# Hybrid decoder step on eight cores: the window mask moves from a matmul into a fused VectorE instruction, sample states become the stationary operand

## What was changed

The mask matmuls of prompt attention go. One VectorE instruction per head (tensor_tensor_reduce) reads the scores in PSUM, adds the mask, scales by -1/8, writes the result back over the scores, and reduces with a minimum that starts from the negated sink, which gives the negated maximum; the exponential then has a scale of -1. The maximum is signalled per half of a block.

For the samples, the output is built transposed: the cast state is the stationary operand, four pieces of 128 x 128, and 8 query columns move through each; Qz is not needed. KZ now has all 128 rows, with those of other samples zeroed, and is built per sample by VectorE in four buffers. At the end of a head the transposed output is copied to SBUF and transposed back by four fp32 matmuls into bank 6. The order table of all engines is chosen anew, and the constants shrink with it. The instruction is built with a call of mybir.codegen_inst_isa_subclasses(nc) at the end.

```diff
...
@@ -200,16 +200,13 @@
         cf[:, CF_MCS + h] = 1.0 / qs / 16.0
         cf[:, CF_EP + h] = EPS / qp / qp
         cf[:, CF_EPS + h] = EPS / qs / qs
-    for r in range(4):
-        cf[:, CF_KZM + r] = (i % 32) // 8 == r
+    for b in range(NB):
+        cf[:, CF_KZM + b] = i // DS == b
     ident = np.eye(128)
     ones = np.ones((128, 128))
     cur = (i[:, None] <= i[None, :]).astype(np.float64)
     same = (i[:, None] // DS) == (i[None, :] // DS)
     new = (same & ((i[None, :] % DS) >= (i[:, None] % DS))).astype(np.float64)
-    qzm = np.zeros((128, 4, 128))
-    for r in range(4):
-        qzm[:, r, :] = ((i % 32) // 8 == r)[None, :]
     kk = np.arange(256)[None, :]
     qq = i[:, None]
     ok = np.where(kk < 128, kk > qq, kk - 128 <= qq)
...
@@ -622,11 +619,11 @@
 
         gk = []
         for h in H4:
-            gk += [(("o", h), 7)] + [(("pk", n), 6) for n in range(h * 32, h * 32 + 32)] + [(("gt", h), 6)]
+            gk += [(("o", h), 7)] + [(("pk", n), 6) for n in range(h * 32, h * 32 + 32)] + [(("ot", h), 6), (("gt", h), 7)]
         GR = Ring(gk)
         g_events = []
         for h in H4:
-            g_events += [("pk", n) for n in range(h * 32, h * 32 + 32)] + [("gt", h)]
+            g_events += [("pk", n) for n in range(h * 32, h * 32 + 32)] + [("ot", h), ("gt", h)]
         g_full = sig("g_full", g_events)
 
...
@@ -793,6 +791,8 @@
 
         def g_free(k):
             if k[0] == "o":
+                return otd, k[1]
+            if k[0] == "ot":
                 return gon, k[1]
             return (snw, k[1]) if k[0] == "pk" else (uts, k[1])
@@ -1035,17 +1035,11 @@
                     q.wait_ge(k1e, t)
                     if t > 0:
                         q.wait_ge(car, t - 1)
-                    for kvh in range(2):
-                        if w < 256:
-                            for u in range(2):
-                                e.matmul(bks[kvh][:, u * 256:u * 256 + w], ident, cb[:, CB_MPR + k0:CB_MPR + 256], start=u == 0, stop=False)
-                        else:
-                            e.matmul(bks[kvh][:, :], ident, cb[:, CB_MPR:CB_MPR + 512], start=True, stop=False)
                     for u in range(2):
                         for kvh in range(2):
                             rows = slice(kvh * 64, (kvh + 1) * 64)
                             ins = e.matmul(bks[kvh][:, u * 256:u * 256 + w], A1["qT1"][rows, 2 * jp + u, b * 128:(b + 1) * 128],
-                                           kT1[rows, b * 128 + k0:b * 128 + 256], start=False, stop=u == 1)
+                                           kT1[rows, b * 128 + k0:b * 128 + 256], start=u == 0, stop=u == 1)
                             if u == 1:
                                 ins.then_inc(*c_full(("s1", t, i, kvh)))
 
@@ -1242,19 +1236,26 @@
             gq = G1["gq"]
             for n in range(NU):
                 h, b, a = n // (NB * 2), n // 2 % NB, n % 2
-                g, r = b // 4, b % 4
-                rows = slice(32 * g, 32 * g + 32)
                 if n % (NB * 2) == 0:
                     o = bank_of(q, GR, ("o", h), g_free)
                     q.wait_ge(gqd, h)
-                    e.matmul(o[:, :], gq[:, 1536:1664], gq[:, 512:1024], start=True, stop=False)
-                    q.wait_ge(qzd, h)
+                    for i in range(4):
+                        e.matmul(o[:, i * 128:(i + 1) * 128], gq[:, 512 + i * 128:512 + (i + 1) * 128], gq[:, 1536:1664], start=i == 0, stop=False)
                 q.wait_ge(cas, n)
-                e.matmul(o[rows, :], G1["Qz"][:, a, r, rows], G1["S0h"][:, n % 2, :], start=False, stop=r == 3 and a == 1)
+                for i in range(4):
+                    e.matmul(o[:, i * 128 + b * DS:i * 128 + (b + 1) * DS], G1["S0h"][:, n % 2, i * 128:(i + 1) * 128],
+                             gq[:, a * 128 + b * DS:a * 128 + (b + 1) * DS], start=False, stop=(n + 1) % (NB * 2) == 0 and i == 3)
                 bk = bank_of(q, GR, ("pk", n), g_free)
-                e.matmul(bk[:, :], G1["KZ"][rows, r, a * 128:(a + 1) * 128], gq[rows, 512:1024], start=True, stop=True).then_inc(*g_full(("pk", n)))
+                q.wait_ge(kzd, n // 2)
+                e.matmul(bk[:, :], G1["KZ"][:, n // 2 % 4, a * 128:(a + 1) * 128], gq[:, 512:1024], start=True, stop=True).then_inc(*g_full(("pk", n)))
                 yield
                 if (n + 1) % (NB * 2) == 0:
+                    bk = bank_of(q, GR, ("ot", h), g_free)
+                    q.wait_ge(otd, h)
+                    for i in range(4):
+                        ins = e.matmul(bk[:, i * 128:(i + 1) * 128], G1["S0"][:, n % NR, i * 128:(i + 1) * 128], ident_f, start=i == 0, stop=i == 3)
+                    ins.then_inc(*g_full(("ot", h)))
+                    yield
                     tb = bank_of(q, GR, ("gt", h), g_free)[:, :].bitcast(BF16)
                     q.wait_ge(ggt, h)
                     for i in range(4):
@@ -1389,12 +1390,11 @@
                 def ex1(i):
                     w = 256 if t > 0 or i >= 4 else 128
                     st = A1["st"][:, i % 3, :]
-                    q.wait_ge(smx, (t, i))
                     for e_ in C4:
                         bk = banks[CR.bank[("s1", t, i, e_ // 2)]]
-                        q.wait_ge(c_full, ("s1", t, i, e_ // 2))
+                        q.wait_ge(smx, (t, i, e_ // 2))
                         e.activation(out=A1["pn"][:, i % 2, e_, 0:w], in_=bk[:, (e_ % 2) * 256:(e_ % 2) * 256 + w], func=AF.Exp,
-                                     bias=st[:, 4 + e_:5 + e_], scale=0.125).then_inc(*exd((t, i, e_)))
+                                     bias=st[:, 4 + e_:5 + e_], scale=-1.0).then_inc(*exd((t, i, e_)))
                     q.wait_ge(sks, (t, i))
                     e.activation(out=st[:, 16:20], in_=st[:, 8:12], func=AF.Exp, bias=0.0, scale=1.0).then_inc(*exd((t, i, "k")))
 
@@ -1507,14 +1507,17 @@
                 cast(n)
                 yield
                 if (n + 1) % (NB * 2) == 0:
+                    q.wait_ge(g_full, ("pk", n))
+                    q.wait_ge(s1d[n % NR], n)
+                    e.activation(out=G1["S0"][:, n % NR, :], in_=banks[7][:, :], func=AF.Copy, bias=0.0, scale=1.0).then_inc(*otd(h))
+                    yield
                     q.wait_ge(ggr, h)
-                    q.wait_ge(s1d[n % NR], n)
-                    e.activation(out=G1["S0"][:, n % NR, :], in_=banks[7][:, :], func=AF.Identity, bias=gst[:, h % 2, 11:12],
+                    e.activation(out=G1["S0"][:, n % NR, :], in_=banks[6][:, :], func=AF.Identity, bias=gst[:, h % 2, 11:12],
                                  scale=gst[:, h % 2, 9:10]).then_inc(*gon(h))
                     yield
                     q.wait_ge(g_full, ("gt", h))
                     e.activation(out=G1["uTs"][:, h * 4:(h + 1) * 4, :],
-                                 in_=banks[6][:, :].bitcast(BF16)[:, 0:512].rearrange("p (a b) -> p a b", a=4),
+                                 in_=banks[7][:, :].bitcast(BF16)[:, 0:512].rearrange("p (a b) -> p a b", a=4),
                                  func=AF.Copy, bias=0.0, scale=1.0).then_inc(*uts(h))
                     yield
 
@@ -1745,14 +1748,23 @@
                     w = 256 if t > 0 or i >= 4 else 128
                     jp = i % 4
                     st = A1["st"][:, i % 3, :]
-                    for kvh in range(2):
+                    q.wait_ge(cb2d, 0)
+                    q.wait_ge(nsd, 0)
+                    if i >= 3:
+                        q.wait_ge(osd, (t, i - 3))
+                    for e_ in C4:
+                        kvh, u = e_ // 2, e_ % 2
                         bk = banks[CR.bank[("s1", t, i, kvh)]]
                         q.wait_ge(c_full, ("s1", t, i, kvh))
-                        e.tensor_reduce(out=st[:, kvh * 2:kvh * 2 + 2], in_=bk[:, :].rearrange("p (a s) -> p a s", a=2)[:, :, 0:w],
-                                        axis=mybir.AxisListType.X, op=ALU.max).then_inc(*q.step())
-                        y = q.n
-                        yield
-                    yield from small((t, i), st, y, nsk[:, jp * 4:jp * 4 + 4], sp[:, SP_SINK + jp * 4:SP_SINK + jp * 4 + 4])
+                        ins = e.tensor_tensor_reduce(out=bk[:, u * 256:u * 256 + w], in0=bk[:, u * 256:u * 256 + w], in1=cb[:, CB_MPR + 256 - w:CB_MPR + 256],
+                                               scale=-0.125, scalar=nsk[:, jp * 4 + e_:jp * 4 + e_ + 1], op0=ALU.add, op1=ALU.min,
+                                               accum_out=st[:, 4 + e_:5 + e_])
+                        if u == 1:
+                            ins.then_inc(*smx((t, i, kvh)))
+                        yield
+                    q.wait_ge(smx, (t, i, 1))
+                    e.tensor_tensor(out=st[:, 8:12], in0=sp[:, SP_SINK + jp * 4:SP_SINK + jp * 4 + 4], in1=st[:, 4:8], op=ALU.add).then_inc(*sks((t, i)))
+                    yield
 
                 def nrm1(i):
                     b, jp = i // 4, i % 4
@@ -1925,25 +1937,25 @@
             e = q.e
```

(59 more changed lines are left out.)

## The computation

```python
# prompt attention, layer 1: q in blocks of 128, keys in a band of 256
s = jnp.einsum('bnqhgd,bnkhd->bnhgqk', q, k) * (SWA_HEAD_DIM ** -0.5)     # 64 ** -0.5
s = jnp.where(mask[None, :, None, None, :, :], s, NEG_INF)
m = jnp.maximum(jnp.max(s, axis=-1, keepdims=True), sink)
p = jnp.exp(s - m)
p = p / (jnp.sum(p, axis=-1, keepdims=True) + jnp.exp(sink - m))
# retention, layer 0; for samples there is one chunk of 8 tokens and a given state (256 x 512 per head)
def step(s, qkv):
    qc, kc, vc = qkv
    scores = jnp.einsum('bihd,bjhd->bhij', qc, kc) * intra[None]
    o = jnp.einsum('bhij,bjhe->bihe', scores, vc)
    o = o + jnp.einsum('bihd,bhde->bihe', qc, s) * q_decay[None, :, :, None]
    s = s * chunk_decay[None, :, None, None] + jnp.einsum('bjhd,bjhe->bhde', kc * k_decay[None, :, :, None], vc)
    return s, o
```

## Where the time went without the edit

| | us |
|---|---|
| time, median of 3 runs | 2115.21 (2113.46 to 2165.93) |
| span of the profiled execution, slowest core | 2116.4 |
| TensorE (PE) busy | 1979.2 (94%) |
| VectorE (DVE) busy | 1151.9 (54%) |
| ScalarE (ACT) busy | 770.9 (36%) |
| GpSimd (POOL) busy | 206.4 (10%) |

### Its profile

The page is one execution under the profiler, slowest core; times in us unless marked ns, Lnnn a source line. Parts: engine busy times, 40 slices in busy tenths (PEclk is TensorE's granted clock), DMA queues, the critical chain, the costliest instruction groups (busy, mean ns, idle before and its releaser), DMA issues.

```text
span 2116.4 us, 38629 instructions; the slowest of 8 cores (2100.8 to 2116.4 us)
## 1 busy us (share of the span) xinstructions
PE 1979.2 (94%) x12058; PEld 964.3 (46%) x12058; DVE 1151.9 (54%) x2907; ACT 770.9 (36%) x1480; POOL 206.4 (10%) x385
## 2 busy tenths in 40 slices
PE   4788799998999999989999989999999999998997
PEld 2344344443444444434444344444555555454554
DVE  3656455663366656446556657665445645656223
ACT  1344232442245336234334334433224535442111
POOL 0100011011111121111111111111000000000000
PEclk9899899998999999989999999999999999998998
DMA  8997989899865899988566765676553233332333
GB/s 190 221 204 168 223 196 213 210 198 222 237 204 176 224 216 218 215 220 239 193 201 211 227 202 192 193 220 205 182 125 120 78 128 97 120 112 98 109 123 99
DMA packets 128644, 382.36 MB, mean 181 GB/s; under 512 B 19872, under 2 KB 21920, under 8 KB 128416
## 3 DMA queue, kind: packets, MB, share of 16 engines
q1 hardware_dynamic: 86128, 255.09, 37.7%
q0 software_dynamic: 42320, 124.80, 28.8%
HBM read 334.88 MB, written 104.60 MB: 208 GB/s over the span
## 4 chain that ended last, share of the span: by engine, by line
PE 79%; DMA 9%; DVE 6%; issue 4%; ACT 1%; SPq 1%; POOL 0%; DVEq 0%; ACTq 0%; POOLq 0%
PE pb L853 38%; PE pb L1227 12%; PE pb L904 9%; PE pb L915 4%; DMA srs<-arG 4%; PE pb L1253 1%; PE pb L1255 1%; PE pb L1058 1%; DVE hT L1885 1%; PE pb L1043 1%; PE pb L1192 1%; PE pb L946 1%; PE pb L1047 1%; PE pb L1218 1%; PE pb L958 1%
## 5 line engine op out<-in xcount | busy, mean ns | idle before, releaser
L853 PE MATMUL pb<-hT,wf 128*128 128x512 bf16 x2816 | 655.0, 382 | 5.1 <-DMA wf<-wbd 3.5
L853 PEld LDWEIGHTS pb<-hT,wf 128*128 128x128 bf16 x2816 | 266.4, 98 | 309.3 <-issue 25.2
L1227 PE MATMUL pb<-arF,wf 128*128 128x512 bf16 x1408 | 323.2, 381 | 3.2 <-DMA wf<-wt 3.1
L904 PE MATMUL pb<-wl,hT 128*128 128x512 bf16 x1024 | 242.3, 385 | 1.7 <-DVE arL L1587 0.8
L1227 PEld LDWEIGHTS pb<-arF,wf 128*128 128x128 bf16 x1408 | 133.2, 98 | 156.7 <-issue 11.7
L853 PE MATMUL pb<-hT,wl 128*128 128x512 bf16 x800 | 194.5, 389 | 6.8 <-DVE xT L1820 1.8
L1916 DVE TENSOR_TENSOR xT<-pb,xT 128x512 f32<-128x512 f32 x128 | 88.4, 691 | 162.5 <-PE pb L1227 162.1
L904 PEld LDWEIGHTS pb<-wl,hT 128*128 128x128 bf16 x1024 | 97.4, 99 | 115.0 <-issue 13.0
L1396 ACT ACTIVATE arL<-pb,arL 128x256 bf16<-128x256 f32 (+1 forms) x256 | 98.8, 471 | 125.8 <-DVE arL L1738 125.8
L1911 DVE TENSOR_TENSOR arF<-arF,pb 128x512 bf16<-128x512 f32 x88 | 60.5, 687 | 124.0 <-PE pb L853 123.6
L853 PEld LDWEIGHTS pb<-hT,wl 128*128 128x128 bf16 x800 | 77.3, 99 | 102.4 <-issue 23.0
(11 more groups left out here) (202 smaller groups left out, 2420.3 us busy)
## 6 DMA issues: line engine op xcount, KB each, us to landing
wl<-wbd SPq DMA_DIRECT2D x123, 512.0 KB, 5.6
wf<-wbd SPq DMA_DIRECT2D x120, 512.0 KB, 4.2
wf<-wbd SPq DMA_DIRECT2D x96, 352.0 KB, 3.7
arG<-st_in POOLq DMA_DIRECT2D x128, 256.0 KB, 4.7
srs<-arG POOLq DMA_DIRECT2D x128, 256.0 KB, 4.5
wl<-wt POOLq DMA_DIRECT2D x41, 512.0 KB, 10.7
wbd<-wl SPq DMA_DIRECT2D x41, 512.0 KB, 10.6
wf<-wt POOLq DMA_DIRECT2D x40, 512.0 KB, 10.7
```

The lines of the kernel that those rows point to most:

```text
L853: ins = e.matmul(bk[:, :n], unit[:, kc, cols], h[:, kc, :n], start=kc == 0, stop=kc == KC - 1)
L904: ins = e.matmul(bk[:, :], src[:, kc, c0:c0 + 128], unit[:, kc % 4, :], start=kc == 0, stop=kc == KC - 1)
L1227: ins = e.matmul(bk[:, :], unit[:, f, :], AFF["aT"][:, f, :], start=f == 0, stop=f == FH - 1)
```

## On the chip

New time over old: 1.0113, so slower.

The kernel after takes 2140.88 us (median of 4 runs) against 2115.65 us for the kernel before: ratio 1.0113, 95% interval 1.0091 to 1.0136. It is slower by about 1%, where 3% faster was forecast. The profiled execution after has a span of 2134.2 us, that of before 2116.4 us. (The medians include runs disturbed on one die, the ratios don't.)

The account below looks back on a forecast made before the run. The prediction took TensorE, busy for 94% of the span, to bound the kernel. Savings of 42 and 26 us less some 4 gave minus 64; 2115 - 64 + 3 for new waits = 2054 us, range 2022 to 2088 in 8 of 10 cases.

Parts of the forecast that it names:

- TensorE bounds the kernel, so work taken from it shortens the time: Whole kernel: TensorE busy for 94% of the span, so removed work shortens time almost one for one, unless a new wait appears.
- the sum: TensorE's terms: states save 42 us, mask matmuls 26 us, fp32 transposes add some 4 us; together minus 64 us.
- A few new waits: Whole kernel: a few new waits were called likely, entered as plus 3 us.
- its strongest counter: Fused instruction takes twice the estimate, or exponentials lack cover: 0.8 us waits in each of 64 blocks, 51 us, about 2102.
- The two narrow matmuls of a state fall from 0.74 to 0.41 us: Sample states on TensorE: one whole-array matmul and four of 8 columns replace them, saving 0.33 us for each of 128.
- the 42 of the sum: Sample states on TensorE: 0.33 us saved x 128 states gives 42 us.
- The mask matmuls are worth 26 us: Prompt attention on TensorE: two 512-column mask slots per block, about 0.43 us, over 60 blocks give 26 us.
- the 0.42 that was estimated: Prompt attention on VectorE: each of four 256-column instructions per block takes 0.424 us, as a 256-column neighbour does.
- The fp32 transposes add some 4 us: Sample output at head ends: fp32 transposes of four heads add some 4 us to TensorE.
- the 0.05 estimated from 65 columns: Sample states on TensorE: each 8-column matmul was taken at 0.05 us, from a row of 65-column matmuls.

## Afterwards

### Why the prediction was wrong

The main cause: the order table chosen anew puts TensorE at a sample state before the state's data are there, since three buffers deliver one state only every 6 to 7 us where the states stand close. With the transposition of a head's output left out of both, the new instructions took 2066.05 us in the old order and 2132.69 us in the new one. A fourth buffer alone brought the kernel after from 2140.88 to 2085.33 us, and the time that TensorE waited for states to be cast from 49.5 to 2.2 us.

- *TensorE bounds the kernel, so work taken from it shortens the time.* Right only while the data keep up. The sample states run beside TensorE in a loop of their own: load, cast, matmuls, update, store, and the store must land before its buffer is loaded again. In a dense stretch of the kernel after, loads were issued at 1205.63, 1212.96 and 1219.88 us, each just after a store had landed, since GpSimd's program puts each load, which waits for a store, ahead of the next store. The DMA stores of states hold 20% of the chain that ended last, against 4% before. No term of the sum stood for this loop. The trace before had the signs: GpSimd's loads of states spent 502.7 us, in 102 waits, behind stores, although TensorE waited only 5.5 us for casts. That wait, kernel before:

```profile
POOL arG L2012 <- DMA srs<-arG: 502.7, 102, 15.7
```

- *"A few new waits": 3 us.* This is the step that failed. TensorE's idle time rose by 65.8 us (137.2 to 203.0), 44.0 of them in the waits for casts (5.5 to 49.5). The prediction named bad cover in a new order as its strongest counter, but laid it at the exponentials of the attention, with 2102 us; it came at the sample states. The table was taken as neutral, though it is a part of the change that can cost more than the rest brings. By 560 us it has cast 7 states where the old one has 11, and between the third and the fourth head it pauses 37.7 instead of 17.0 us. The other states stand closer: in the third head, with four buffers, one follows another after 5.6 us in the new order and 6.5 us in the old one, and three buffers gave the new order one per 6.0 us. What the late start and the pause each cost isn't shown.
- *The two narrow matmuls of a state fall from 0.74 to 0.41 us.* Right in direction, and better in size where nothing disturbs a state: 0.32 us in the trace after. The states alone, in the old order, took 41.4 us from TensorE's busy time, close to the 42 of the sum, but 24.7 us from the time (2090.04 against 2114.76): the faster states ran into the same loop, with 17.7 us of waits for casts against 5.5.
- *The mask matmuls are worth 26 us.* Right: the fused instruction alone, in the old order, took 2091.46 us, 23.3 us less. Its 0.490 us and the 0.144 us of reading the accumulator overlap, to about 0.41 us a head, near the 0.42 that was estimated. The exponentials are hardly short of cover: in the kernel after the idle time ahead of the attention's matmuls is 16.1 us, before 6.9.
- *The fp32 transposes add some 4 us.* About right: they are busy for 4.4 us. With them and the copy ahead of them left out, the kernel after took 2132.69 us, 5 to 8 us less, which isn't clear of the scatter between runs.
- *The clock* was in no term. The granted clock fell from 0.971 to 0.960 on the slowest core, and 2816 FFN matmuls that nothing in the change touches became 12.6 us longer (655.0 to 667.6). Idle gaps can cost a second time in this way: just behind a wait of 4.16 us for a cast, eight matmuls took 3.20 us, 0.40 each instead of 0.21; the granted clock was 0.50 from 1210 to 1216 us, its lower level of 1.2 GHz. The Trainium skill, page "TensorE: Matmul & The Clock Gate", section "HAM oscillation — how this bites in real kernels", tells of this pattern, waits for DMA that throttle the matmuls behind them; the trace agrees. But the waits for casts explain little of the 12.6 us: with a fourth buffer, and 2.2 us of such waits left, the same matmuls still took 665.1 us. What else in the new order lowers the clock isn't shown.

With the old table, a fourth buffer and no transposition the change took 2057.08 us, and TensorE was busy for 1906.6 us, 72.6 less than before, where the sum had 68 without the transposes. So the sum of TensorE's terms held; what failed was taking a new order to be free. That this time is near the forecast of 2054 is in part luck: the fourth buffer was no part of the change, and no run gives one to the kernel before.

What stays open: with four buffers the new order still takes 2085.33 us against 2057.08 for the old one, of which the transposition explains 5 to 8. In the remaining 20 us the traces show TensorE waiting longer for the group norm of the prompt (18.2 us against 10.7) and a lower clock (0.962 against 0.968); no run separates these. Which entries of the table make the states late was not tried one by one. Nor was a GpSimd program that issues a state's store ahead of the next load, which might let two stores overlap without another buffer.

### What to carry to other kernels

A transfer loop beside the bounding engine has a rate of its own. Read it from the program's order of issue as well as from the number of buffers: here one engine issues loads and stores in turn, each load waits for a store to land, and with three buffers that leaves one store under way, so that a state takes 6 to 7 us; a fourth buffer lets two be under way. Work that gets faster, or an order that leaves the states less time, makes that rate the bound, although the DMA engines are not full on average (0.74 here). When a change comes with a newly chosen order, run the old order with the new instructions first: here, without the transposition, the instructions brought 49 us in the old order (2114.76 to 2066.05), and the new order took 67 back (2132.69).

### What the runs showed of the hardware

- Four matmuls of 8 columns, each with stationary weights of its own, hold TensorE for 0.10 us together (1369.17 to 1369.27), 0.025 us each, less than the 0.05 estimated from 65 columns, though a weight load is listed with 0.096 us: the loads overlap.
- A 512-column matmul on 32 columns of the array, followed by one on 32 rows, took 0.32 us from start to start, one on the whole array 0.22. The Trainium skill, page "TensorEngine Tiling (Array Packing)", section "Key Properties", says that changing the tiling mode drains the engine; the 0.10 us more per matmul are in accord with that.
- A load of 256 KB took 4.4 us from issue to landing and a store 4.8 us (medians of the kernel after, where from 570 to 1500 us the DMA engines are 0.74 busy). The Trainium skill, page "DMA: Bandwidth & Descriptors", section "Anatomy of one DMA — SWDGE (gpsimd) path", gives a fit from which a transfer of this size is estimated at 2.6 us; the measurement decides, and a round reckoned from the page would have come out too short.
